# The encoder block's first stage reordered, and the last expert pair's w_down taken by column halves of both experts

**Profiler page.** One profiled execution on the slowest core, in us unless ns is written; L12 is line 12 of the kernel. 1 busy time (PEld: TensorE's weight loads), 2 busy tenths in 40 slices (PEclk: granted clock), 3 DMA queues, 4 the chain that ended last, 5 costly groups with the idle time before them and its releaser, 6 DMA issues.

```text
span 1212.6 us, 13280 instructions
## 1 busy us (share of the span) xinstructions
PE 1130.1 (93%) x5382; PEld 523.6 (43%) x5382; DVE 425.1 (35%) x946; ACT 152.1 (13%) x332; POOL 0.4 (0%) x6
## 2 busy tenths in 40 slices
PE   5989999999999999999999999999989899989896
PEld 1668678866333333333333343333333333332332
DVE  5277336614723233241313142231413131313133
ACT  2111132402010110101010110101010101010102
POOL 0000000000000000000000000000000000000000
PEclk9989999998999999999999999999999999999999
DMA  9996942467999999999999999999999999999994
GB/s 369 398 367 250 405 181 105 173 276 288 368 428 429 426 428 428 428 428 428 428 429 427 429 427 426 429 426 429 428 426 429 426 428 428 426 429 428 427 426 181
DMA packets 38723, 464.75 MB, mean 383 GB/s; under 512 B 5232, under 2 KB 6192, under 8 KB 10640
## 3 DMA queue, kind: packets, MB, share of 16 engines
q1 hardware_dynamic: 35376, 460.06, 90.7%
q10 hardware_dynamic: 3296, 3.93, 1.1%
HBM read 462.93 MB, written 1.05 MB: 383 GB/s over the span
## 4 chain that ended last, share of the span: by engine, by line
PE 71%; DMA 21%; ACT 3%; DVE 3%; ACTq 1%; issue 1%; SPq 0%; DVEq 0%
PE ps L940 27%; DMA arena<-in_w_gate_up 19%; PE ps L966 14%; PE ps L662 6%; PE ps L927 5%; PE ps L973 3%; PE ps L797 2%; PE ps L820 2%; PE ps L752 2%; PE ps L884 2%; ACT arena L1277 1%; DMA arena<-in_w_ada 1%; PE ps L653 1%; ACT arena L1270 1%; DMA arena<-in_lambda_qk 1%
## 5 line engine op out<-in xcount | busy, mean ns | idle before, releaser
L940 PE MATMUL ps<-arena 128*64 128x512 f32 x2048 | 452.3, 596 | 15.6 <-DMA arena<-in_w_gate_up 15.3
L940 PEld LDWEIGHTS ps<-arena 128*64 128x64 f32 x2048 | 142.6, 137 | 320.2 <-issue 286.6
L966 PE MATMUL ps<-arena 128*64 128x512 f32 x1024 | 226.8, 595 | 9.6 <-ACT arena L1270 9.6
L1710 DVE TENSOR_SCALAR arena<-ps 128x512 f32<-128x512 f32 x32 | 22.1, 692 | 430.1 <-PE ps L940 430.1
L966 PEld LDWEIGHTS ps<-arena 128*64 128x64 f32 x1024 | 70.5, 137 | 144.6 <-issue 130.9
L1266 ACT ACTIVATE arena<-arena 128x512 f32<-128x512 f32 x32 | 20.2, 630 | 741.6 <-DVE arena L1710 741.6
L662 PE MATMUL ps<-arena 128*128 128x256 f32 x448 | 99.8, 385 | 0.3 <-DMA arena<-in_w_in 0.3
L662 PEld LDWEIGHTS ps<-arena 128*128 128x128 f32 x448 | 86.1, 193 | 16.4 <-issue 3.5
L1752 DVE TENSOR_TENSOR arena<-ps,arena 64x512 f32<-64x512 f32 x64 | 44.1, 689 | 122.9 <-PE ps L966 122.2
L927 PEld LDWEIGHTS ps<-arena 128*128 128x128 f32 x512 | 58.4, 192 | 12.2 <-issue 12.2
L927 PE MATMUL ps<-arena 128*128 128x128 f32 x512 | 61.4, 278 | 0.0
(11 more groups left out here) (244 smaller groups left out, 617.4 us busy)
## 6 DMA issues: line engine op xcount, KB each, us to landing
arena<-in_w_gate_up SPq DMA_DIRECT2D x127, 2048.0 KB, 38.5
arena<-in_w_down SPq DMA_DIRECT2D x61, 2048.0 KB, 36.7
arena<-in_w_ada SPq DMA_DIRECT2D x11, 2048.0 KB, 16.4
arena<-in_w_in SPq DMA_DIRECT2D x10, 2048.0 KB, 14.6
arena<-in_w_down SPq DMA_DIRECT2D x6, 1024.0 KB, 41.7
arena<-in_w_ada SPq DMA_DIRECT2D x2, 1024.0 KB, 24.4
arena<-in_w_hy_out SPq DMA_DIRECT2D x1, 2048.0 KB, 12.7
arena<-in_w_attn_out SPq DMA_DIRECT2D x1, 2048.0 KB, 17.3
```

The costliest lines, as they stand in the source:

```text
L940: last = mm(ps[64 * h:64 * h + 64, 4 + b, :], hTp[:, k, s * 64:(s + 1) * 64], w[:, o:o + 512], start=False, stop=(k == KD - 1))
L966: last = mm(ps[64 * h:64 * h + 64, out_bank, :], lhs, rows[:, qq * D + h * 512:qq * D + (h + 1) * 512], start=(q == 0), stop=(q == 7))
```

**Old kernel.**

| what | value |
|---|---|
| median of three runs | 1214.3 us |
| the profiled execution's own time / its span | 1214.39 us / 1212.6 us |
| TensorE matmul busy | 1130.1 us (93%) |
| DMA over the span | 464.75 MB, mean 383 GB/s; 426 to 429 GB/s in most slices from 333 us on |
| TensorE idle before the gate-up matmuls (line 940), for weight DMA | 15.3 us in all |
| last stretch of weight DMA in the chain of waits | 1081.27 us, 45.40 us long |
| `w_ada` transfer at the start of the chain of waits | 2.10 us, 17.16 us long |
| padding memsets on GpSimd in the front | 50.34 and 50.38 us |
| VectorE's first four convolutions in the front | 61.12 to 67.05 us |
| VectorE's weighing after them (lines 1465, 1467) | 67.08 to 75.52 us |
| unit 0's first matmul (line 662) | 37.89 us, after 0.30 us idle for `w_in` |
| last pair's first gate-up | 1146.19 us, 15.64 us for 64 matmul instructions; the second took 13.95 us |
| last pair's first w_down | starts at 1185.03 us |
| last scatter | starts at 1200.38 us, 3.68 us |

**Computes.**

```python
mod = silu(c) @ w_ada + b_ada            # shift/scale/gate 1 and 2
h = rms_norm(x, norm_mix_g) * (1 + scale1) + shift1
u = h @ w_in + b_in                      # Hyena x0, x1, v | q, k, v | two gates
k_fwd, k_bwd = implicit_filters(...)     # three sine layers, then w4 and decay
y_hy = hyena_branch(...); y_at = diff_attention(..., lam, ...)   # lam from exp of lambda_qk sums
x = x + gate1 * ((sig(g0) * (y_hy @ w_hy_out) + sig(g1) * (y_at @ w_attn_out)) @ w_mix_out)
h = rms_norm(x, norm_ffn_g) * (1 + scale2) + shift2
# top 4 of 32 experts by h @ w_router + b_router:
#   y_e = ((up + 1) * gate * sigmoid(1.702 * gate)) @ w_down[e] + b_down[e]
return rms_norm(x + gate2 * sum_e(weight_e * y_e), final_norm_g)
```

**Change tried.** In the front: `x` goes on the weight queue and is squared before the first sine; the reciprocal roots and the scaled `x` move between the angles; the first half of the first `w_in` block has a semaphore of its own, and unit 0 takes its rows in plain order; `w_router` and the inverse transform's table are laid out so that each partition reads one run, and both are sent together with the biases, `lambda_qk` into other words; the exponentials for lambda come after the evacuation of the transposed convolution input. At the end: the rows of `w_down` are stored with each 512-column half together, for all experts; the last pair loads and multiplies the left half of both experts, then the right; the scatter of the pair before it stands ahead of its gate-up; the left half of the last scatter stands before the last quarter of w_down, and the squares of the left half are taken ahead of the last scatter.

```diff
-        def piece(c):
-
-            return slots[fixed_slot[0 if c // 2 else L_DB]][:, 2048 * (c % 2):2048 * (c % 2 + 1)]
+        def piece(s, c, h):
+
+            k = fixed_slot[(L_DA + c, 0 if c else L_DB)[s]]
+            return slots[k][:, 2048 * h:2048 * (h + 1)]
...
             sp.dma_start(prmT, a["t_cols"]).then_inc(S["prm_in"], 16)
+            sp.dma_start(x, a["x"][0].rearrange("(t p) d -> p t d", p=P)).then_inc(S["x_in"], 16)
             tables = {0: (at("tab", 0, TAB1), a["t_small"], "tab_in"), 1: (at("uc", 0, 1024), a["t_decay"], "decay_in"),
                       3: (at("dft"), a["t_dft"], "dft_in"), 4: (at("tab", TAB1, TABW - TAB1), a["t_late"], "late_in")}
+            first_half = {("ada", 0, 3): "ada_half", ("in", 0, 0): "in_half"}
...
+                elif b in first_half:
                     for h in range(2):
                         sp.dma_start(front_words(b)[:, 2048 * h:2048 * (h + 1)], block_source(b)[:, 2048 * h:2048 * (h + 1)])\
-                            .then_inc(s_front[n % 6] if h else S["ada_half"], 16)
+                            .then_inc(s_front[n % 6] if h else S[first_half[b]], 16)
...
-                for c in range(NC):
-                    free(p, L_DA + c)
-                    down(place(p, L_DA + c), e_a, c)
-                for c in range(4):
-                    if c % 2 == 0:
-                        free(p, L_DB + c // 2)
-                    sp.dma_start(piece(c), w_dn[bass.ds(e_b, 1), c // 2, :, 2048 * (c % 2):2048 * (c % 2 + 1)]
-                                 .rearrange("o p n -> p (o n)")).then_inc(s_last[c], 16)
+                for h in range(2):
+                    for c in range(NC):
+                        for s, e in enumerate((e_a, e_b)):
+                            if h == 0:
+                                free(p, (L_DA, L_DB)[s] + c)
+                            sp.dma_start(piece(s, c, h), w_dn[bass.ds(e, 1), c, :, 2048 * h:2048 * (h + 1)]
+                                         .rearrange("o p n -> p (o n)")).then_inc(s_last[4 * h + 2 * c + s], 16)
...
+                if n:
+                    w = front_in(("in", blk, 0))
+                else:
+                    w = block_view(("in", 0, 0))
+                    pe.wait_ge(S["in_half"], 16)
...
-                        for kk in range(KD):
-                            k = kk // 2 + 4 * (kk % 2) if n == 0 else kk
+                        for k in range(KD):
                             if n == 0 and c == 0:
-                                pe.wait_ge(S["h1_act" if kk % 2 else "h1_sb"], kk // 2 + 1)
+                                pe.wait_ge(S["h1_act" if k > 3 else "h1_sb"], k % 4 + 1)
+                                if k == 4:
+                                    front_in(("in", 0, 0))
                             last = mm(bank(b, 256, c * 256), w[:, k, cc * P:(cc + 1) * P], hT[:, k, :],
-                                      start=(kk == 0), stop=(kk == KD - 1))
+                                      start=(k == 0), stop=(k == KD - 1))
...
-                                      rows[:, qq * D + h * 512:qq * D + (h + 1) * 512],
+                                      rows[:, h * 2048 + qq * 512:h * 2048 + (qq + 1) * 512],
...
+            def down_half(p, h, c):
+                for s in range(2):
+                    pe.wait_ge(s_last[4 * h + 2 * c + s], p * 16 + 16 * (1 - FIXED))
+                for qq in range(4):
+                    q = 4 * c + qq
+                    for s, act in enumerate((actT, actT2)):
+                        last = mm(ps[64 * s:64 * s + 64, 4 + h, :], act[:, q % 4, (q // 4) * 64:(q // 4) * 64 + 64],
+                                  piece(s, c, h)[:, qq * 512:(qq + 1) * 512], start=(q == 0), stop=(q == 7))
+                last.then_inc(S["consumed"], 1)
+
             def looped_pair(p):
 
+                pe.wait_ge(S["loop_y"], p)
+                scattered(0, 1, False)
+                scattered(1, 1, False).then_inc(S["sc_done"], 1)
                 pe.wait_ge(S["mask_rdy"], p + 1)
-                pe.wait_ge(S["y_rdy"], p * 2)
                 gate_up(p, 0)
-                pe.wait_ge(S["pt_sb"], p)
-                scatter()
                 pe.wait_ge(S["act_rdy"], p * 2 + 1)
                 act_transpose()
                 gate_up(p, 1)
@@ -1084,23 +1102,29 @@
                 pe.wait_ge(S["act_rdy"], p * 2 + 2)
                 pe.wait_ge(S["ga_sb"], p * 2 + 1)
                 act_transpose()
-                down([place(p, L_DA + c) for c in range(NC)], actT, 4)
                 pe.wait_ge(S["actT_rdy"], p * 2 + 2)
                 pe.wait_ge(S["wt_rdy"], p + 1)
                 place_weights()
-                pe.wait_ge(S["ga_sb"], p * 2 + 2)
-                down([(piece(c), s_last[c], p * 16 + 16 * (1 - FIXED)) for c in range(4)], actT2, 5)
-
+                down_half(p, 0, 0)
+                down_half(p, 0, 1)
+                down_half(p, 1, 0)
+                pe.wait_ge(S["pt_sb"], p + 1)
+                pe.wait_ge(S["y_rdy"], p + FIXED + 1)
+                scattered(0, 0, False)
+                scattered(1, 0, False).then_inc(S["sc_half"], 1)
+                down_half(p, 1, 1)
+
+            pe.wait_ge(S["y_rdy"], FIXED * 2)
+            pe.wait_ge(S["pt_sb"], FIXED)
+            scattered(0, 0, False)
+            scattered(1, 0, False)
             pe.wait_ge(S["tables"], 2)
             n_pairs = pe.value_load(table_i[0:1, 48:49], min_val=E // 2, max_val=ITEMS // 2)
             with pe.Fori(FIXED, n_pairs) as p:
                 looped_pair(p)
-            pe.wait_ge(S["pt_sb"], n_pairs)
             pe.wait_ge(S["loop_y"], n_pairs)
-            scattered(0, 0, True).then_inc(S["sc_part"], 1)
-            pe.wait_ge(S["y_rdy"], n_pairs * 2)
-            for t, h in ((0, 1), (1, 0), (1, 1)):
-                scattered(t, h, True).then_inc(S["sc_part"], 1)
+            scattered(0, 1, True).then_inc(S["sc_part"], 1)
+            scattered(1, 1, True).then_inc(S["sc_part"], 1)
...
-            act.dma_start(x, a["x"][0].rearrange("(t p) d -> p t d", p=P)).then_inc(S["x_in"], 16)
...
             for t in range(TT):
                 A(xn[:, t, :], x[:, t, :], ACT.Square, accum_out=ss[:, t:t + 1]).then_inc(S["x_sq"], 1)
+            sine(1)
             sine(2)
             sine(3)
...
-            act.dma_start(at("lam"), a["lambda_qk"][0].rearrange("a b -> (a b)").partition_broadcast(P))\
-                .then_inc(S["lam_in"], 16)
+            act.dma_start(lam_rows, a["lambda_qk"][0].rearrange("a b -> (a b)").partition_broadcast(P)).then_inc(S["lam_in"], 16)
...
+            act.dma_start(wr, a["w_router"].rearrange("p (k e) -> p k e", k=KD)).then_inc(S["wr_in"], 16)
+            act.dma_start(inv, a["t_inv"].rearrange("p (f t) -> p f t", f=4)).then_inc(S["inv_in"], 16)
             for b in range(2):
                 act.dma_start(sel_bias[E * b:E * b + E, :], a["b_gate_up"][0, :, D * b:D * (b + 1)]).then_inc(S["gub_in"], 16)
-            act.dma_start(at("br"), a["b_router"][0].partition_broadcast(P)).then_inc(S["br_in"], 16)
-            act.dma_start(inv, a["t_inv"].rearrange("(f p) t -> p f t", p=P)).then_inc(S["inv_in"], 16)
-
-            act.wait_ge(S["lam_a"], 1)
-            sig(act, A(lam2, lam2, ACT.Exp), "lam_e", 1)
-            act.dma_start(wr, a["w_router"][0].rearrange("(k p) e -> p k e", p=P)).then_inc(S["wr_in"], 16)
+            act.dma_start(at("br"), a["b_router"][0].partition_broadcast(P)).then_inc(S["bv_in"], 16)
...
+            act.wait_ge(S["lam_a"], 1)
+            sig(act, A(lam2, lam2, ACT.Exp), "lam_e", 1)
             for n in range(12, 16):
...
+                act.wait_ge(S["sc_half"], p + (1 - FIXED))
...
+            for h in range(2):
+                for t in range(TT):
+                    if h:
+                        act.wait_ge(S["sc_part"], t + 1)
                     A(junk[:, 512 * (2 * t + h):512 * (2 * t + h + 1)], ps[:, 2 * t + h, :], ACT.Square,
...
             v.wait_ge(S["x_sq"], TT)
             rstd(rs, ss, D)
-            v.wait_ge(S["hid_2"], 1)
-            v.wait_ge(S["f3_ps"], 1)
-            angle(3, ps[0:64, 2, 0:256])
+            v.wait_ge(S["hid_rdy"], 1)
+            v.wait_ge(S["f_ps"], 2)
+            angle(2, ps[0:64, 1, 0:256])
             step(V.tensor_scalar(xn[:, 0, :], x[:, 0, :], rs[:, 0:1], None, ALU.mult))
             V.tensor_scalar(xn[:, 1, :], x[:, 1, :], rs[:, 1:2], None, ALU.mult).then_inc(S["xn_rdy"], 1)
+            v.wait_ge(S["hid_rdy"], 2)
+            v.wait_ge(S["f_ps"], 3)
+            angle(3, ps[0:64, 2, 0:256])
...
+            def y_half(p, h, ready):
+
+                v.wait_ge(S["consumed"], used(p, L_DA + 2 + 2 * h))
+                V.tensor_tensor(y[:, 512 * h:512 * (h + 1)], ps[:, 4 + h, :], gate2B[:, 512 * h:512 * (h + 1)], ALU.mult)\
+                    .then_inc(S[ready], 1)
...
-                y_copy(used(p, L_DB), 0, 4)
                 placed(p)
-                y_copy(used(p, PAIR), 1, 5, "loop_y")
```

(76 more changed lines are left out.)

**Forecast.** TensorE and the weight stream were taken to alternate as the limit, carrying front shifts to the end. Front minus 7.8 us, end plus 5 to 6.6: net about minus 2 us, 1212 us, range 1206.5 to 1217.5.

**After the run.** The kernel needs nearly the same time, 0.26% less.

The changed kernel takes 1212.07 us (median of 16 runs, 1210.93 to 1213.59) where the kernel before takes 1214.59 us beside it: a ratio of 0.9974, 95% interval 0.9963 to 0.9984. It is faster by 2.5 us, 0.2%. The profiled execution took 1211.58 us and spans 1209.8 us.

A forecast was written before the change was run, and what follows sets the result against it.

The forecast's parts named there:

- ScalarE's held queue made TensorE idle: Front: router-weight transfer holds ScalarE's queue 9.28 us, delaying evacuation to 60.17; TensorE idles 4.74 us, which go.
- the router's transfer was held by its own 128-byte runs: Front: with the router-weight transfer made contiguous, evacuation can begin near 50.4 us instead of 60.17.
- The slow restart, 2.8 us: Front, modulation matmuls and the next 128: run warm once the idle goes, worth another 2.8 us.
- the early order of x and the angles gives nothing: Early front: these orders stay behind the modulation weights landing at 19.3 us and give nothing.
- 0.3 of which had been forecast: Front: the half-block of w_in gives 0.3 us.
- the front's shift survives the long middle: Between front and end: TensorE frees the weight stream's slots, so a shift of the front reaches the end unchanged.
- The last pair, plus 5 to 6.6 us: End: scatter move, idle's clock cost and wait for both transposed activations together lose 5 to 6.6 us.
- The scatter ahead of the gate-up: Last pair: TensorE waits about 3.0 us for the activation the scatter had hidden; chain some 3.2 us longer.
- The clock behind that idle: Last pair, after TensorE's wait for the activation: the idle may cost up to 1.7 us of clock.
- The second transposed activation: Last pair, w_down: both experts' halves need both transposed activations, ready at 1186.60 against a 1185.03 start: plus 1.7 us.
- The left scatter inside w_down: End: leaves the tail but lengthens w_down by the same 1.8 us, so brings nothing.

The follow-up runs named there:

- first-stage edits: Kernel before with every edit of the front, none on w_down, the scatters, `y_half` or the final squares: 1205.94 us, ratio 0.9934.

**Why the prediction held in its total, and which steps failed.**

The forecast was 1212 us, 2 us faster, as a gain of 7.8 us in the front against a loss of 5 to 6.6 us in the last pair. Measured: 1212.07 us against 1214.59. Main cause of the outcome: with the first-stage edits alone the kernel took 1205.94 us, so the front is worth 8.7 us against the 1214.64 us beside it, and the last pair's edits cost 6.1 us of that. The front's gain is chiefly the end of one held DMA issue: with the inverse table and the router's weights laid out in one run per partition, and nothing else, the kernel took 1207.12 us against 1214.21. The last pair's loss is chiefly one moved scatter half: with the scatter's right half (two matmuls) put back behind the gate-up the kernel took 1207.34 us, 4.7 less than with the whole change.

- **That ScalarE's held queue made TensorE idle: right.** Evacuation began at 60.17 us and begins at 48.30; TensorE's 4.74 us of idle ahead of the second modulation are gone. With the router's layout alone the hold was 10.06 us and that idle 5.91; with both layouts alone the hold was 0.33 us and the idle gone as well.
- **That the router's transfer was held by its own 128-byte runs, and that making it contiguous frees the queue: wrong.** With that layout alone the kernel took 1214.56 us against 1214.64, and the issue was held 10.06 us where it had been 9.28. What held the issue stood before it in the queue: with the inverse table ahead of it turned from 512 rows into one run per partition as well, the hold is 0.33 us. Pieces counted here and not bytes, as the table has 512 KB in both layouts. The change brought both layouts, so the forecast of its effect came out right for a wrong reason. The Trainium skill, "DMA: Bandwidth & Descriptors", section "Why a DMA increments its semaphore by 16 and not by 1", says that "one descriptor moves one contiguous run of the last dim". The traces agree: with only the table's layout changed, the packets of ScalarE's queue fell from 2400 to 2016, which is 512 less 128, at 3.93 MB in both.
- **The slow restart, 2.8 us: right.** The modulation matmuls went from 1.94 to 1.06 us and the 128 behind them from 29.71 to 27.89: 2.70 us. In the trace of before, the 4.74 us of idle are followed by a granted clock of 0.50 (from 75.6 to 80 us), the lower of the two levels (1.2 and 2.4 GHz). The Trainium skill, "TensorE: Matmul & The Clock Gate", section "What's actually happening", has the throttled state as the default, which activity releases; the 0.50 after idle agrees.
- **That the early order of x and the angles gives nothing: wrong.** The second modulation block landed at nearly the same time (its matmuls began at 18.85 us, before 19.31), but ran 1.92 us where it had run 3.64; the first block ran from 13.55 us where it had run from 10.94, so TensorE's idle between the two is shorter. Unit 0 started 2.2 us earlier, 0.3 of which had been forecast. The order alone took 1213.23 us, a ratio of 0.9985 (0.9973 to 0.9996), and its profiled execution ran the second block in 3.64 us at the same spacing, so this part is small, not certain in each execution, and what decides it stays open.
- **That the front's shift survives the long middle: right.** 9.7 us at unit 8, 9.3 us at the last wait for gate-up weights; with the first-stage edits alone the last scatter starts 9.17 us earlier.
- **The last pair, plus 5 to 6.6 us: right in total, 6.5 in the traces and 6.1 by the runs, with one of its terms too small.** The scatter ahead of the gate-up moves it 3.6 us (from -9.32 to -5.69), of which 0.5 comes back, as the transposition of the activation follows the gate-up after 2.97 us and not 3.47: 3.1 us where 3.2 were forecast. The clock behind that idle cost 3.3 us and not "up to 1.7", and this is the term that failed: from the transposition to the end of the second gate-up took 18.72 us (1176.15 - 1157.43) where it took 15.43 (1180.73 - 1165.30). The second transposed activation cost 2.0 us where 1.7 were forecast: 1.55 us of waiting, which is what the rows of before give (1186.60 - 1185.03 is 1.57), and 0.44 us of weight-placing matmuls that had stood behind the first expert's w_down. The left scatter inside w_down came out even, as forecast: w_down to the final scatter 1.5 us longer, from there to the first output row 1.7 shorter.
- **What hid the larger clock cost was not forecast.** The first gate-up took 15.64 us in the profiled execution of before and 13.96 after. In six of the profiled kernels it stands right behind a wait of 1.50 us and one short group of matmuls: in three it took 15.60 to 15.65 us, in the other three 13.95 to 14.04. In the two where the scatter, or half of it, stands in between, it took 13.96. So the 1.7 us may be luck or the scatter's doing; no run separates them.
- **That the idle costs clock: right, and shown by a run.** With the scatter's right half put back behind the gate-up the wait was 1.06 us, the granted clock 1.00, the second gate-up 13.95 us, and the kernel took 1207.34 us.

The misses partly cancelled: in the traces the front gave 9.7 us for 7.8, the middle lost 0.4 of it, and the last pair took 6.5 for the 5.8 in the middle of its range. That leaves 2.8 us by the traces and 2.5 by the runs, where 2 were forecast; that the total is so close is in part luck. Whether the table's layout alone, with the router's old runs behind it, would free the queue was not tried, and what sets the length of a hold is open.

**What to carry to other kernels.**

When an engine's DMA issue shows several microseconds, look at what stands ahead of it in that queue and in how many pieces, before changing the transfer that shows the time; and see which of that engine's computing waits behind the issue. Before moving matmuls from behind a stage to ahead of it, ask what they were hiding there: here TensorE's wait of 2.97 us cost its own length and then 3.3 us more in slow matmuls. A gain in a front that is tied to the end by a saturated weight stream can be worth nearly its full size, here 9.3 of 9.7 us, where the stream is released by the engine that got faster.

**What the runs showed of the hardware that was not expected.**

A transfer of many pieces is itself handed over quickly, and the next one pays: the table's 512 rows were taken in 0.46 us and held the router behind them for 10.06; the router's 1024 runs were taken in 0.46 us and held the table for 25.00. The hold did not make the transfer land later: at the same place in the order, the router's weights landed 41.0 us after the start of their issue with a hold of 10.06 us and 43.0 with one of 0.33. What cost time was that the engine that issues them stood still.

From 10 to 23 us the granted clock reads 1.00 in nearly every trace, both where 16 modulation matmuls took 3.64 us and where the same 16 took 1.92; only with the router's layout alone did it read 0.50 over such a block (18.8 to 23.0 us), which took 3.64 us. In that stretch the durations of equal matmuls tell the speed better than the granted clock does.

A wait of 1.50 us a little ahead of the last pair's first gate-up was followed by slow matmuls in some profiled executions and not in others (a granted clock of 0.65 from 1145.1 to 1150.0 us before the change, 1.00 behind the same wait in three other kernels); a wait of 2.97 us was followed by a clock of 0.50.
